# Normalized units on VectorE, and the first expert's inputs picked by TensorE

### What is the reference?

```python
x = x + mix
x = x + hier_moe(rmsnorm(x, norm2_g), ...)

def hier_moe(xn, w_rg, b_rg, w_re, b_re, w_gate, w_up, w_down):
    t = xn.reshape(-1, D_MODEL)
    lg = t @ w_rg + b_rg                       # 4 groups
    gsel = argmax(lg)
    le = (t @ w_re + b_re)                     # 32 experts
    le_sel = le of the chosen group            # 8 experts
    top_p, top_i = top_k(softmax(le_sel), 2)
    expert_id = gsel * 8 + top_i
    combine = one_hot(expert_id) * (pg_sel * top_p)
    for wg, wu, wd, c in experts:
        acc += c * ((silu(t @ wg) * (t @ wu)) @ wd)
```

### What does the change do?

VectorE now makes the normalized units in one operation each, two of them while TensorE makes the prefix sums of the routing, three after the places are known; ScalarE's scaling and GpSimd's multiplies are gone. The clearing of `xb` on GpSimd comes after the scatter instead of before it, and each unit's scatter waits for that unit. For expert 0 no rows are gathered: VectorE makes for each unit a 0/1 matrix (`pick0`: token's rank in expert 0 equals column), and TensorE multiplies `tn` by these, 8 x 5 matmuls of 80 columns, which gives the turned rows at once in `wideA`.

```diff
+        p3 = area(AT_RAW[2] + EW)
+        rank0 = sb(p3, "rank0", [P, UNITS])
+        pick0 = sb(p3, "pick0", [P, UNITS, BR])
...
-            act.wait_ge(x_recip, 2 * UNITS)
-            act.wait_ge(x2_set, KC)
-            for c in range(UNITS):
-                act.activation(tn[:, c, :], x2[:, c, :], ACT.Copy, scale=small_sb[:, 16 + c:17 + c])\
-                   .then_inc(nx["scaled"], 1)
...
+            def normed_unit(c):
+                dve.scalar_tensor_tensor(tn[:, c, :], x2[:, c, :], small_sb[:, 16 + c:17 + c], g2row[:, :],
+                                         ALU.mult, ALU.mult).then_inc(x_scaled, 1)
+
+            dve.wait_ge(x2_set, KC)
+            for c in range(2):
+                normed_unit(c)
+
             dve.wait_ge(route_pe, 2)
...
+            link(dve.tensor_copy(rank0[:, :], earlier[:, :, 0]))
+            for u in range(UNITS):
+                ins = dve.tensor_scalar(pick0[:, u, :], misc[:, M_IOTA:M_IOTA + BR], rank0[:, u:u + 1], r32[0][:, u, 0:1],
+                                        ALU.is_equal, ALU.mult)
+            ins.then_inc(pick_set, 1)
             link(dve.tensor_reduce(total, proj[1][:, 0:UNITS * E].rearrange("p (u e) -> p e u", e=E), X, ALU.add))
...
             assert chain[0] == R_PLACES, chain
+            for c in range(2, UNITS):
+                normed_unit(c)
...
-            pe.wait_ge(*(arrived or (e_x[k], 8 * (b - k) + 16)))
+            pe.wait_ge(*(arrived or (e_x[k], 8 * (b - k) + 16 * k)))
...
+        def first_rows(pe):
+
+            pe.wait_ge(pick_set, 1)
+            pe.wait_ge(x_scaled, 2 * UNITS)
+            for c in range(KC):
+                for u in range(UNITS):
+                    v = tn[:, u, :].rearrange("s (p c) -> s c p", c=KC)
+                    mm = pe.matmul(wideA[:, c * P:c * P + BR], v[:, c, :], pick0[:, u, :], start=(u == 0),
+                                   stop=(u == UNITS - 1))
+            mm.then_inc(e_xt, 1)
+
         def phase4_tensor(pe):
-            rows_turned(pe, 0, 0)
+            first_rows(pe)
...
-            pool.wait_ge(p3_in, 48)
-            for c in range(UNITS):
-                pool.wait_ge(nx["scaled"], c + 1)
-                pool.tensor_tensor(tn[:, c, :], tn[:, c, :], g2row[:, :], ALU.mult).then_inc(x_scaled, 1)
-            pool.wait_ge(x_scaled, 2 * UNITS)
-            for k in range(2):
-                pool.memset(xb[k][:, :], 0.0).then_inc(oT_zero, 1)
-
             pool.wait_ge(route, R_PLACES)
             for c in range(UNITS):
                 rows = frames(c).stop
+                pool.wait_ge(x_scaled, UNITS + c + 1)
                 for k in range(2):
                     pool.indirect_dma_start(
...
+            for k in range(2):
+                pool.memset(xb[k][:, :], 0.0).then_inc(oT_zero, 1)
             pool.wait_ge(spread_rows, 16 * 2 * UNITS)
...
-            for b in range(3):
+            for b in range(1, 3):
                 rows_in(b)
```

More of the change, by code:

```diff
@@ L65 @@
 DEC_STEPS, DEC_ACTS = 11, 7
-R_PAIRS, R_GAP, R_PLACES, ROUTE_STEPS = 24, 26, 33, 62 + (TOK - 1) // BR
+R_PAIRS, R_GAP, R_PLACES, ROUTE_STEPS = 24, 26, 34, 63 + (TOK - 1) // BR
 C_ID, C_UPPER, C_FIRST, C_ONES, C_BEFORE, C_LEVEL = (P * k for k in range(6))
 C_MISC = C_LEVEL + P * (LEVELS + 1)
-M_VALID, M_ALOG, M_DT, M_RBIAS, M_IOTA, M_PLACE, M_END = 0, 5, 13, 21, 57, 97, 98
+M_VALID, M_ALOG, M_DT, M_RBIAS, M_IOTA, M_PLACE, M_END = 0, 5, 13, 21, 57, 57 + BR, 58 + BR
 CONSTS = C_MISC + M_END
@@ L272, in encoder_layer @@
         brow = sb(p3, "brow", [P, 3, OVER])
+        p3.close()
+        p3 = area(AT_RAW[2] + EW)
+        rank0 = sb(p3, "rank0", [P, UNITS])
+        pick0 = sb(p3, "pick0", [P, UNITS, BR])
         p3.close()
@@ L797, in encoder_layer @@
                                                                  ("p3_in", "route", "route_act", "route_pe", "zero_set", "zero_out"))
-        spread_rows = sem("spread_rows")
+        spread_rows, pick_set = sem("spread_rows"), sem("pick_set")
         e_w, e_wd = ([sem(f"e_{n}{r}") for r in range(RING)] for n in ("w", "wd"))
@@ L2100, in spread @@
         return np.broadcast_to(np.asarray(row).reshape(1, -1), (P, np.asarray(row).size))
-    iota = spread(np.arange(40, dtype=np.float32))
+    iota = spread(np.arange(BR, dtype=np.float32))
     consts = np.concatenate([table, valid, spread(a_log[0]), spread(dt_bias[0]),
```

### What did one profiled run look like?

The page is one execution under the profiler, slowest core; times in us unless marked ns, Lnnn a source line. Parts: engine busy times, 40 slices in busy tenths (PEclk is TensorE's granted clock), DMA queues, the critical chain, the costliest instruction groups (busy, mean ns, idle before and its releaser), DMA issues.

```text
span 1269.9 us, 20365 instructions
## 1 busy us (share of the span) xinstructions
PE 1153.3 (91%) x7843; PEld 1030.0 (81%) x7843; DVE 795.6 (63%) x998; ACT 545.0 (43%) x736; POOL 190.2 (15%) x215
## 2 busy tenths in 40 slices
PE   4999999999999999999998999996089999999970
PEld 3999999999999999999998989985066666666640
DVE  4347467375573764745837644436568888888846
ACT  4434232332322323323233222234157878878742
POOL 0012030030110300303003000002521211211103
PEclk9999999999999999999998999999589999999985
DMA  5242222221221312212221235843559999999946
GB/s 189 67 162 84 69 91 79 96 99 55 94 83 68 103 60 99 83 66 82 83 74 48 73 100 217 283 170 119 221 193 370 381 383 369 390 391 381 347 145 223
DMA packets 50684, 212.36 MB, mean 167 GB/s; under 512 B 7920, under 2 KB 10576, under 8 KB 38128
## 3 DMA queue, kind: packets, MB, share of 16 engines
q1 hardware_dynamic: 36400, 170.98, 37.5%
q0 software_dynamic: 8880, 32.61, 7.2%
q10 hardware_dynamic: 5360, 8.17, 1.8%
HBM read 191.08 MB, written 31.00 MB: 175 GB/s over the span
## 4 chain that ended last, share of the span: by engine, by line
PE 69%; DVE 10%; issue 7%; POOL 6%; DMA 4%; ACT 3%; ACTq 0%; SPq 0%; DVEq 0%; POOLq 0%
PE proj L644 22%; PE proj L1395 13%; PE wideB L1416 7%; PE proj L1039 6%; PE wideA L414 4%; PE proj L972 3%; PE wideB L408 3%; PE small L1039 2%; PE wideA L1378 2%; DMA eraw<-in_w_up 2%; POOL qg L601 1%; PE small L448 1%; DVE wlo L656 1%; POOL decay L603 1%; POOL decay L599 1%
## 5 line engine op out<-in xcount | busy, mean ns | idle before, releaser
L644 PE MATMUL proj<-xnh,whi 128*128 128x288 f32 x1152 | 347.0, 301 | 7.2 <-DVE xnl L2002 7.1
L644 PE MATMUL proj<-xnl,whi 128*128 128x288 f32 x1152 | 346.1, 300 | 0.0
L644 PE MATMUL proj<-xnh,wlo 128*128 128x288 f32 x1152 | 344.7, 299 | 0.0
L644 PEld LDWEIGHTS proj<-xnh,whi 128*128 128x128 f32 x1152 | 217.2, 189 | 8.3 <-issue 6.4
L1490 DVE TENSOR_TENSOR elo<-eraw,ehi 128x2048 fp32r<-128x2048 f32 x96 | 218.7, 2278 | 3.2 <-ACT ehi L1485 3.2
L644 PEld LDWEIGHTS proj<-xnl,whi 128*128 128x128 f32 x1152 | 217.3, 189 | 0.0
L644 PEld LDWEIGHTS proj<-xnh,wlo 128*128 128x128 f32 x1152 | 217.1, 188 | 0.2
L1485 ACT ACTIVATE ehi<-eraw 128x2048 fp32r<-128x2048 f32 x96 | 183.2, 1909 | 1.5 <-DMA eraw<-in_w_up 1.4
L656 DVE TENSOR_TENSOR wlo<-wraw,whi 128x1024 fp32r<-128x1024 f32 x72 | 93.5, 1298 | 43.0 <-ACT whi L652 43.0
L1395 PE MATMUL proj<-ehi,xbh 128*80 128x512 f32 x256 | 103.5, 404 | 1.8 <-DVE xbl L1502 1.8
L652 ACT ACTIVATE whi<-wraw 128x1024 fp32r<-128x1024 f32 x72 | 75.8, 1053 | 67.9 <-PE proj L644 61.6
(11 more groups left out here) (318 smaller groups left out, 2108.3 us busy)
## 6 DMA issues: line engine op xcount, KB each, us to landing
wraw<-in_w_in SPq DMA_DIRECT2D x72, 512.0 KB, 3.3
eraw<-in_w_gate SPq DMA_DIRECT2D x28, 1024.0 KB, 8.7
eraw<-in_w_up SPq DMA_DIRECT2D x28, 1024.0 KB, 16.6
eraw<-in_w_down SPq DMA_DIRECT2D x28, 1024.0 KB, 13.8
wraw<-in_w_out SPq DMA_DIRECT2D x24, 512.0 KB, 4.3
scr_y<-yout SPq DMA_DIRECT2D x32, 320.0 KB, 12.7
grow<-scr_row POOLq DMA_DIRECT2D x8, 640.0 KB, 4.2
scr_gate<-gate ACTq DMA_DIRECT2D x16, 288.0 KB, 2.1
```

The costliest lines, as they stand in the source:

```text
L644: mm = pe.matmul(out, w[:, kc, :], x[:, kc, hh * HALF:(hh + 1) * HALF], start=(j == 0), stop=(j == 23))
```

### What were the times without the change?

| | |
|---|---|
| median of 3 runs | 1272.44 us (1271.56 to 1273.33) |
| profiled execution | 1271.66 us, its span 1269.9 us |
| TensorE busy | 91% of the span |
| VectorE, ScalarE, GpSimd busy | 63%, 43%, 15% |
| mean granted TensorE clock | 0.963 |
| slice of 889 to 921 us: TensorE busy, clock, transfers | 0 tenths, 0.5, 221 GB/s |
| slices of 952 to 1206 us: TensorE busy, transfers | 9 tenths, 347 to 391 GB/s |
| one VectorE pass over 128x1024 f32 (`wlo`) | 1298 ns mean |

### What was expected?

The prediction took the serial chain from last output tile to first expert as the bound. Its terms overlap: the wait ending last, the second expert's rows, moves 16.7 us earlier, and it predicted 1256.5 us, between 1251 and 1263.

### What happened to the run time?

New time over old: 0.9927, so faster.

The changed kernel took 1263.35 us (median of 4 runs, 1260.88 to 1264.47) against 1272.19 us before (4 runs, 1271.56 to 1273.33): a ratio of 0.9927, 95% interval 0.991 to 0.9944, or 8.8 us less. The profiled execution took 1263.68 us, its span is 1261.9 us. The forecast was 1256.5 us, so a little over half of the forecast gain came; the median lies 0.35 us above the forecast range of 1251 to 1263 us.

The account below looks back on a forecast made before the run.

Parts of the forecast that it names:

- First step: Routing chain before the scatter: 9.5 us shorter without GpSimd's multiplies, about 1.2 given back, so scatter starts 8.3 us earlier.
- Second step: First expert's input: 80 selection instructions replace waiting for scatter and gather, likely 10.5 us; columns at 907.5 instead of 924.0.
- TensorE comes to its products warm: First expert's products: TensorE's clock, slow when the selection starts, is up by the time they begin; no separate size.
- Third step: Second expert's rows: still need scatter and gather, end last at 914.4; their transposes start 16.7 us earlier, about 914.5.
- The rival in the forecast: Selection matmuls stay at the slow clock and cost more, expert stage ends with its transfers: 1276 us; slower 0.02.

### Why the forecast had the direction right and the gain too large

The forecast was 1256.5 us, 15.9 less, within 1251 to 1263 us; measured were 1263.35 us, 8.8 less, just above that range.

**The main cause of the gain is that GpSimd no longer multiplies while VectorE runs the routing steps.** With the normalized units moved to VectorE and the first expert still scattered and gathered, the kernel took 1262.06 us (ratio 0.9925, interval 0.9905 to 0.9944), as fast as the whole change (0.9927, 0.991 to 0.9944). In the kernel before, the steps stretched by GpSimd had 2.26 us where the same step had 0.20 alone; after the change the five stretched steps take 0.18 to 0.33 us. Which steps were stretched tells the cause. The timeline of VectorE in the kernel before, while GpSimd multiplied (until 892.75 us), and the end of ScalarE's scaling:

```profile
885.84 2.41 DVE L1291 TENSOR_TENSOR r<-lg,r 128x160 f32<-128x160 f32 x1
888.29 0.43 DVE L1293 TENSOR_REDUCE r<-r 128x40 f32<-128x160 f32 x1
888.75 0.20 DVE L1270 TENSOR_REDUCE r<-r 128x5 f32<-128x40 f32 x1
888.98 1.53 DVE L1271 TENSOR_TENSOR r<-r,r 128x40 f32<-128x40 f32 x1
```

```profile
882.94 2.17 ACT L1219 ACTIVATE tn<-x,stats 128x1024 f32<-128x1024 f32 x2
```

The two-input steps waited, up to about the length of one multiply (9.32 us for four, 2.33 each), and the one-input reductions between them ran as they do alone. The Trainium skill says in "GPSIMD Engine Reference", section "Key points", that GpSimd shares its SBUF interfaces with VectorE and contends with VectorE instructions that have two SBUF inputs; these rows agree. ScalarE's scaling, which the change also takes away, is not the cause: it was over at 885.11 us, and three of the five stretched steps began after that.

**First step, the routing chain shorter by 9.5 us, 1.2 given back for the selection matrices: right.** GpSimd's scatter of the rows was forecast at 893.5 us and came at 894.34, in an execution whose stage began 0.8 us later. The first two units fitted beside the prefix sums, as forecast.

**Second step, 80 selection instructions in 8.5 to 13.5 us, likely 10.5: this step failed.** They took 19.36 us. Two things in it were wrong. At the slow clock the forecast's own price makes 13.5 us for the 80, so 5.9 us of the excess are the price of an instruction; the other 3.0 us, from 10.5 to 13.5, are a rise of the clock that did not come.

- The price of an instruction was taken from the transposes, 0.17 us at the slow clock and 0.11 at the fast one. Measured were 19.36 / 80 = 0.24 us. With 40 moving columns instead of 80 the same 80 instructions took 19.23 us, and with weights read without a stride 17.34 us. So the moving columns don't set the price, and a tenth of it is the stride of the weights. Transfers and other engines don't set it either: the pace was the same with transfers at 388 GB/s and at 25. What is left is the load of 128x128 f32 weights, made twice for each of 40 matmuls; loads were busy for 19.15 of 19.30 us. That is inferred, since no run changed the size of the weights. The Trainium skill has in "TensorE: Matmul & The Clock Gate", section "Step-by-step: what each phase is for", that the time of a weight load goes with its columns; no run here tests it, and the transposes, which load 128 columns too, took 0.17 us. Why strided transposes are cheaper than strided matmuls, no run here shows.
- The clock was expected to rise on the way. It stayed at 0.50 for the whole selection although TensorE was shown busy for 19.29 of 19.30 us. With 512-column matmuls ahead of it the clock was at 1.00 when the selection began, after an idle gap of 1.88 us, and fell back within 1 us; the selection still took 19.34 us. With such matmuls in between as well, the clock was at 0.50 at first and then at 1.00, and an instruction cost about 0.18 us by an estimate, which makes 14.4 us for the 80. The f32 matmuls of the prefix sums, whose weights have no stride, halved their price at 1.00 (0.20 to 0.10 us), which would make about 10. So whether the fast clock alone would have saved the forecast stays open.

The term was sized 8.9 us too small. The turn of the second expert's rows came 9.2 us less early than forecast (7.5 instead of 16.7 us). The expert stage behind it took 1.6 us less, which the forecast had not counted; at the end 7.1 us of the forecast gain are missing.

**"TensorE comes to its products warm": wrong.** The first 12 products took 5.38 us, to the digit what they took before, at a clock of 0.50 in both. In the other kernels measured here they took 4.33 to 5.38 us; with the units on VectorE and no selection it was 4.46.

**Third step, the second expert's rows end last, so its turn comes 16.7 us earlier: overtaken.** The first expert's columns ended last, and behind them its first 12 products, which stand ahead of the second turn in TensorE's order. The second turn came 7.5 us earlier by the stage's own start. The rows were late as well: their gather was issued at 913.33, where 8.3 us less than before (919.10) would be 910.8. Of these 2.5 us, 0.8 are the later start, and 1.7 the scatter with its landing, whose first two issues took 1.94 and 2.04 us beside VectorE's three units and 0.96 after them.

**So the selection bought nothing on top.** From known places to turned columns it took 23.2 us with the units' 3.7, the scatter and gather that it replaced 23.6 where the units alone were moved, and its matrices lengthen the chain ahead by 1.4. Added alone to the kernel before it gave 7.0 us (1265.01, ratio 0.9947, interval 0.993 to 0.9964), 5.1 of them in this stage: there the units were ready early, and it started without waiting for the places. The two halves compete for the same wait.

**The rival in the forecast** (the selection stays at the slow clock and costs more than the rows show) came true in its mechanism, but at 8.9 us it ate half of the gain and did not turn the sign; its 1276 us was not worked out from rows. That transfers in the expert stage would take the gain back did not happen: from the second expert's turn to the last output copy 303.3 us before, 301.7 after. These 1.6 us and the 2 us more of the selection alone are not traced to the change.

### What carries over to other kernels?

When small two-input VectorE steps on a serial chain take about ten times their own length, look at what GpSimd runs beside them, and move that work into a gap of VectorE's own. Price a small matmul from a matmul of the same operand form, not from a transpose, and count weight loads before moving columns: 40 f32 matmuls are 80 loads. Try two remedies for the same wait one at a time; here each gave 7 to 10 us alone and both gave 8.8.

### What did the runs show of the hardware?

- TensorE shown busy all the time did not raise its clock: under 80 back-to-back f32 matmul instructions of 80 columns it stayed at 0.50 for 19.3 us, and it was 1.00 after 5.4 us of the experts' 512-column products. Where it stood at 1.00 ahead of them, it fell within 1 us of their start, but 1.88 idle us lay between; with a 512-column matmul ahead of each pair it was 0.50 at first too, and came back to 1.00 while they ran.
- Halving the clock doubled the price of the prefix sums' f32 matmuls, whose weights have no stride: 0.10 us each at 1.00 and 0.20 at 0.50. For the selection with strided weights it was 0.24 at 0.50 and, by an estimate with other matmuls in between, about 0.18 at 1.00.
- VectorE and GpSimd slow each other both ways: indirect scatter issues took 1.94 and 2.04 us beside VectorE's units instead of 0.96, and a 1x14 scalar step of VectorE took 2.15 us beside GpSimd's clearing of `xb` in the changed kernel, against 0.34 in the kernel before. Not every step is slowed: the same clearing ran from 892.81 to 894.65 us in the kernel before, and the two-input routing steps beside it kept their 0.20 us.
